# Banded attention with a masked maximum in one DVE operation, and a pre-scaled input from the seventh tile on

**Profiler page.** The page is one execution under the profiler, slowest core; times in us unless marked ns, Lnnn a source line. Parts: engine busy times, 40 slices in busy tenths (PEclk is TensorE's granted clock), DMA queues, the critical chain, the costliest instruction groups (busy, mean ns, idle before and its releaser), DMA issues.

```text
span 2689.3 us, 33793 instructions
## 1 busy us (share of the span) xinstructions
PE 2652.8 (99%) x12651; PEld 2134.0 (79%) x12666; DVE 1610.2 (60%) x2396; ACT 1026.8 (38%) x1326; POOL 393.0 (15%) x114
## 2 busy tenths in 40 slices
PE   8999999999999999999999999999999999999998
PEld 6667888888866678888888788888888888888886
DVE  4467211204987886569999899899434444444444
ACT  4465322214345654333222455555422222222223
POOL 0001455542000002443444100000000000000000
PEclk9999999999999999999999999999999999999999
DMA  4112222222211112232433355446565555555552
GB/s 182 48 48 79 94 94 94 98 95 105 97 63 48 48 63 94 103 117 102 150 147 148 118 211 225 182 186 242 199 215 189 198 197 195 187 187 193 198 198 97
DMA packets 120584, 372.08 MB, mean 138 GB/s; under 512 B 6976, under 2 KB 72640, under 8 KB 91584
## 3 DMA queue, kind: packets, MB, share of 16 engines
q1 hardware_dynamic: 117968, 333.74, 35.2%
q10 hardware_dynamic: 2016, 35.33, 3.4%
q0 software_dynamic: 528, 2.10, 0.2%
HBM read 301.93 MB, written 69.21 MB: 138 GB/s over the span
## 4 chain that ended last, share of the span: by engine, by line
PE 84%; DVE 13%; issue 2%; ACT 1%; DMA 0%; DVEq 0%; POOL 0%; POOLq 0%; ACTq 0%
PE ps L1023 26%; PE ps L1025 25%; PE ps L1024 25%; PE ps L1531 2%; DVE cand_t L2140 1%; DVE z L1889 1%; DVE cand_t L2136 1%; PE ps L1312 1%; DVE sel L2142 1%; DVE topi L2102 1%; DVE topi L2112 1%; DVE sc L2105 1%; DVE sel L2145 1%; DVE bpos L2102 1%; DVE bpos L2112 1%
## 5 line engine op out<-in xcount | busy, mean ns | idle before, releaser
L1023 PE MATMUL ps<-hh,wh 128*128 128x512 f32 x1968 | 786.6, 400 | 8.5 <-DVE wl L1625 8.5
L1025 PE MATMUL ps<-hh,wl 128*128 128x512 f32 x1968 | 769.6, 391 | 0.0
L1024 PE MATMUL ps<-hl,wh 128*128 128x512 f32 x1968 | 768.2, 390 | 0.0
L525 ACT ACTIVATE wh<-raw 128x2048 fp32r<-128x2048 f32 x217 | 414.8, 1912 | 764.6 <-PE ps L1025 763.7
L2169 DVE TENSOR_TENSOR wl<-raw,wh 128x2048 fp32r<-128x2048 f32 x101 | 231.3, 2290 | 432.2 <-ACT wh L525 432.2
L1023 PEld LDWEIGHTS ps<-hh,wh 128*128 128x128 f32 x1968 | 370.8, 188 | 98.9 <-issue 16.8
L1025 PEld LDWEIGHTS ps<-hh,wl 128*128 128x128 f32 x1968 | 370.8, 188 | 80.0
L1024 PEld LDWEIGHTS ps<-hl,wh 128*128 128x128 f32 x1968 | 371.4, 189 | 76.5 <-issue 2.9
L1023 PE MATMUL ps<-gah,wh 128*128 128x512 f32 x1024 | 398.3, 389 | 0.0
L1024 PE MATMUL ps<-gal,wh 128*128 128x512 f32 x1024 | 398.3, 389 | 0.0
L1025 PE MATMUL ps<-gah,wl 128*128 128x512 f32 x1024 | 398.3, 389 | 0.0
(11 more groups left out here) (260 smaller groups left out, 3054.1 us busy)
## 6 DMA issues: line engine op xcount, KB each, us to landing
raw<-in_w_slots SPq DMA_DIRECT2D x217, 1024.0 KB, 4.8
a_spill<-ast SPq DMA_DIRECT2D x64, 512.0 KB, 2.6
gate_table<-stage ACTq DMA_DIRECT2D x8, 4096.0 KB, 13.0
at<-a_spill SPq DMA_DIRECT2D x64, 512.0 KB, 5.7
tt<-gate_table SPq DMA_DIRECT2D x64, 512.0 KB, 6.7
xT<-in_x SPq DMA_DIRECT2D x4, 512.0 KB, 7.6
bt<-in_rel_tiles POOLq DMA_DIRECT2D x1, 2048.0 KB, 10.9
out<-pf SPq DMA_DIRECT2D x5, 256.0 KB, 2.9
```

The source lines that it names most:

```text
L525: act.activation(wh[:, b, :], raw[:, b, :], ACT.Copy).then_inc(sem("w_hi"), 1)
L1023: nc.tensor.matmul(bank, whi, xhi, start=start, stop=False)
L1024: nc.tensor.matmul(bank, whi, xlo, start=False, stop=False)
L1025: return nc.tensor.matmul(bank, wlo, xhi, start=False, stop=stop)
```

**Starting point.**

| what | value |
|---|---|
| time, median of 3 runs | 2691.21 us (2690.07 to 2691.4) |
| profiled execution, its own time | 2691.09 us |
| its span | 2689.3 us |
| PE busy | 2652.8 us (99%) |
| DVE busy | 1610.2 us (60%) |
| ACT busy | 1026.8 us (38%) |
| GpSimd busy | 393.0 us (15%) |
| DVE busy in 680 to 740 us | 60.0 of 60 us |
| DVE busy in 780 to 860 and in 860 to 940 us | 61.56 and 70.14 of 80 us |
| PE busy in 780 to 860 and in 860 to 940 us | 74.51 and 78.58 of 80 us |

**Computes.**

```python
def swa_sink_attention(q, k, v, sinks):          # 16 query heads, 2 key heads, width 64
    ...
    s = jnp.einsum("bnqhgd,bnkhd->bnhgqk", qb, kb) * (HEAD_DIM ** -0.5)   # blocks of 128 x 256
    mask = in_window[None] & not_pad
    s = jnp.where(mask[None, :, None, None], s, NEG)
    m = jnp.maximum(jnp.max(s, axis=-1, keepdims=True), sk)
    e = jnp.exp(s - m)
    p = e / (jnp.sum(e, axis=-1, keepdims=True) + jnp.exp(sk - m))
    o = jnp.einsum("bnhgqk,bnkhd->bnqhgd", p, vb)

def second_block(...):
    h = rmsnorm_2(x, norm1_g[l])
    z = h @ w_in[l] + b_in[l]                    # 42 tiles of 128 columns
    glu_val, glu_gate, q, k, v, g_conv, g_attn = jnp.split(z, ...)
    conv_out = conformer_conv(glu_val, glu_gate, ...)      # 31 taps
    q = rope(q, positions); k = rope(k, positions)         # [t1*cos - t2*sin, t2*cos + t1*sin]
    attn_out = swa_sink_attention(q, k, v, sinks) @ w_attn_o[l]
    merged = sigmoid(g_conv) * conv_out + sigmoid(g_attn) * attn_out
    x = x + merged @ w_out[l]
    ...
```

**Patch.** The score bank of a step (both heads in one bank, alternating by step) becomes two banks, one per head. The mask matmul goes; one DVE tensor_tensor_reduce per head adds the mask, scales, writes the negated scores to SBUF and accumulates their minimum with the sink as start. The exponentials read SBUF instead of PSUM. The value products alternate between banks 6 and 7. The rotary half swap is done by four DMAs per tile issued by GpSimd instead of a matmul. Behind the fourth tile DVE and ACT write the input again, times gain and norm factor; tiles from the seventh on use it, and ACT evicts them from PSUM straight, with bias. The taps of the convolution ahead of the beats are placed anew. Tiles 4 and 5, and 6 and 7, are interleaved piece by piece.

```diff
+RAW_TILES = 6
@@ GpSimd
-            pool.tensor_copy(ident16[:, :], ident).then_inc(sem("msk"), 1)
...
-            for e in range(2):
-                pool.tensor_copy(msk16[:, e, :], msk[:, :]).then_inc(sem("msk"), 1)
...
+            def swap_halves(tile, count):
+
+                pool.wait_ge(sem("ev_in2"), ORDER2.index(tile) + 1)
+                if count == 1:
+                    pool.wait_ge(sem("rk"), 1)
+                elif count > 1:
+                    pool.wait_ge(sem("sw_q"), count - 1)
+                for to in range(0, P, HD // 2):
+                    of = to + HD // 2 if to % HD == 0 else to - HD // 2
+                    pool.dma_start(swapped[to:to + HD // 2, :], u_tile(tile)[of:of + HD // 2, :]).then_inc(sem("swap_in"), 16)
+
+            swap_halves(K2, 0)
+            for p in range(SWA_PAIRS):
+                swap_halves(Q2 + p, p + 1)
@@ ScalarE
-                act.wait_ge(sem("sw_m"), n + 1)
-                if n >= 2:
-                    act.wait_ge(sem("sw_t"), n - 1)
+                act.wait_ge(sem("sw_m"), 2 * n + 2)
                 for e in range(2):
-                    act.activation(spr[:, n % 2, e, c:], ps[:, 3 + n % 2, 2 * P * e + c:2 * P * e + 2 * P], ACT.Exp,
-                                   bias=st[:, 2 + e:3 + e], scale=SCALE, accum_out=st[:, 6 + e:7 + e]
-                                   ).then_inc(sem("sw_e"), 1)
+                    act.activation(spr[:, n % 2, e, c:], spr[:, n % 2, e, c:], ACT.Exp, bias=st[:, 2 + e:3 + e], scale=-1.0,
+                                   accum_out=st[:, 6 + e:7 + e]).then_inc(sem("sw_e"), 1)
...
-                act.activation(u_tile(Q2 + p), ps[:, 6, :], ACT.Copy).then_inc(sem("sw_y"), 1)
+                act.activation(u_tile(Q2 + p), ps[:, 6 + p % 2, :], ACT.Copy).then_inc(sem("sw_y"), 1)
...
-                act.wait_ge(sem("ev_ps"), t + 1)
-                act.activation(u_tile(z), u_tile(z), ACT.Sigmoid if GATE <= z < Q2 else ACT.Identity, bias=v("b_in", z)
+                if t < RAW_TILES:
+                    act.wait_ge(sem("ev_ps"), t + 1)
+                else:
+                    tile_done(act, "in2", t // 2, t % 2)
+                act.activation(u_tile(z), u_tile(z) if t < RAW_TILES else ps[:, IN2_BANKS[t], :],
+                               ACT.Sigmoid if GATE <= z < Q2 else ACT.Identity, bias=v("b_in", z)
                                ).then_inc(sem("ev_in2"), 1)
+
+            def scaled_high(k):
+
+                act.wait_ge(sem("xn"), k + 1)
+                if k < KD - 1:
+                    act.wait_ge(sem("xn_free"), k + 1)
+                else:
+                    tile_done(act, "in2", (RAW_TILES - 1) // 2, 1)
+                act.activation(hh[:, k, :], sqb[:, k % 2, :], ACT.Copy).then_inc(sem("xn_h"), 1)
...
+                if t == RAW_TILES - 1:
+                    for k in range(KD):
+                        scaled_high(k)
@@ TensorE
-            def halves(tile, count):
...
-                nc.tensor.matmul(ps[:, 7, :], rot, u_tile(tile), start=True, stop=True).then_inc(sem("rq_mm"), 1)
...
-                    nc.tensor.matmul(bank[:, :, c:], ident16[:, :], msk16[:, :, c:], start=True, stop=True)
-                nc.tensor.matmul(bank[:, e, c:], z2[h, Q2 + p, i * P:i * P + P],
-                                 kdup[h, kv, (i - 1) * P + c:(i + 1) * P], start=False, stop=True,
-                                 skip_group_check=True).then_inc(sem("sw_sc" if e else "sw_sc0"), 1)
+                pe.wait_ge(sem("sw_q"), p + 1)
+                if n:
+                    pe.wait_ge(sem("sw_m"), 2 * n)
+                for e in range(2):
+                    h = slice(HD * e, HD * e + HD)
+                    last = nc.tensor.matmul(ps[:, 3 + e, c:2 * P], z2[h, Q2 + p, i * P:i * P + P],
+                                            kdup[h, kv, (i - 1) * P + c:(i + 1) * P], start=True, stop=True)
+                last.then_inc(sem("sw_sc"), 1)
...
             def beat(n):
                 if n < SWA_STEPS:
-                    scores(n, 0)
+                    scores(n)
                 if 0 <= n - 2 < SWA_STEPS:
                     turn(n - 2)
-                if n < SWA_STEPS:
-                    scores(n, 1)
                 if 0 <= n - 3 < SWA_STEPS:
                     values(n - 3)
-                if n % NT == 0 and n // NT + 1 < SWA_PAIRS:
-                    halves(Q2 + n // NT + 1, n // NT + 2)
@@ VectorE
+            def scaled_x():
+
+                for k in range(KD + 1):
+                    if k < KD:
+                        if k >= 2:
+                            dve.wait_ge(sem("xn_l"), k - 1)
+                        dve.scalar_tensor_tensor(sqb[:, k % 2, :], xT[:, k, :], v("norm1", k), rs, ALU.mult, ALU.mult
+                                                 ).then_inc(sem("xn"), 1)
+                    if k:
+                        dve.wait_ge(sem("xn_h"), k)
+                        dve.tensor_tensor(hl[:, k - 1, :], sqb[:, (k - 1) % 2, :], hh[:, k - 1, :].bitcast(F32), ALU.subtract
+                                          ).then_inc(sem("xn_l"), 1)
...
-                dve.wait_ge(sem("rq_mm"), count + 1)
-                dve.tensor_tensor(rope_a, ps[:, 7, :], csin[:, 1, :], ALU.mult).then_inc(sem("rp_1"), 1)
+                dve.wait_ge(sem("swap_in"), 64 * count + 64)
+                dve.tensor_tensor(swapped, swapped, csin[:, 1, :], ALU.mult).then_inc(sem("rp_1"), 1)
...
-                dve.tensor_reduce(st[:, 0:2], both, AX_X, ALU.max, negate=True).then_inc(sem("sw_x"), 1)
+                if n >= 2:
+                    dve.wait_ge(sem("sw_t"), n - 1)
+                for e in range(2):
+                    dve.tensor_tensor_reduce(spr[:, n % 2, e, c:], ps[:, 3 + e, c:2 * P], msk[:, c:], -SCALE,
+                                             nsink[:, 2 * p + e:2 * p + e + 1], ALU.add, ALU.min,
+                                             accum_out=st[:, 2 + e:3 + e]).then_inc(sem("sw_m"), 1)
                 taps(1)
-                dve.wait_ge(sem("sw_x"), n + 1)
-                dve.scalar_tensor_tensor(st[:, 2:4], st[:, 0:2], SCALE, nsink[:, 2 * p:2 * p + 2], ALU.mult, ALU.min
-                                         ).then_inc(sem("sw_m"), 1)
...
             def beat(n):
+                taps(1)
                 if 0 <= n - 1 < SWA_STEPS:
                     shares(n - 1)
                 if n < SWA_STEPS:
-                    largest(n)
+                    masked(n)
...
-                taps(2)
+                taps(1)
...
-                scaled_out(t - 1)
-                if 5 <= t < 19:
+                if t <= RAW_TILES:
+                    scaled_out(t - 1)
+                if RAW_TILES <= t < BEAT_TILE0:
                     taps(7 if t % 2 else 5)
-                elif 19 <= t < BEAT_TILE0:
-                    taps(4)
                 if t % 2 == 0 and t < Z2_TILES:
                     weight_low(g0 + t // 2 + 1)
+                if t == 4:
+                    scaled_x()
```

More of the change, by code:

```diff
@@ L8 @@
 F32R = mybir.dt.float32r
-BF16 = mybir.dt.bfloat16
 F16 = mybir.dt.float16
@@ L145 @@
 assert N_SLOTS % 2 == 0 and US % 2 == 0
-CST = ["ident", "mean", "iota", "blk64", "negtri", "negone", "rot", "upper"]
+CST = ["ident", "mean", "iota", "blk64", "negtri", "negone", "upper"]
 VECS = [("attn_norm", 8), ("ffn_norm", 8), ("norm1", 8), ("norm2", 8), ("final", 8), ("out_norm", 8),
@@ L192, in build @@
         vec = sb("vec", [P, NVEC])
-        ident, mean, iota, blk64, negtri, negone, rot, upper = (cst[:, i, :] for i in range(len(CST)))
+        ident, mean, iota, blk64, negtri, negone, upper = (cst[:, i, :] for i in range(len(CST)))
         def v(name, i=0, n=1):
@@ L248, in build @@
         csin = esb("csin", [P, 2, S], stack=two)
-        ident16 = esb("ident16", [P, P], BF16, stack=two)
-        msk16 = esb("msk16", [P, 2, 2 * P], BF16, stack=two)
+        msk = esb("msk", [P, 2 * P], stack=two)
         sstat = esb("sstat", [P, 2, 16], stack=two)
         nsink = esb("nsink", [P, 2 * SWA_PAIRS], stack=two)
-        pos_in = ExitStack()
-        msk = esb("msk", [P, 2 * P], stack=pos_in)
-        pos_in.close()
         kdup = esb("kdup", [P, 2, S], stack=two)
         spr, spt = (x.rearrange("p r (e n) -> p r e n", e=2) for x in (tmp[:, :, :], sqb[:, :, :]))
-        rope_a = lnb[:, 0, :]
+        swapped = lnb[:, 0, :]
         two.close()
@@ L482, in _ @@
             lows(FIRST["down"] + 2, FIRST["in2"])
-            pool.tensor_copy(ident16[:, :], ident).then_inc(sem("msk"), 1)
             pool.memset(msk[:, :], 0.0).then_inc(sem("msk"), 1)
-            pool.wait_ge(sem("msk"), 2)
+            pool.wait_ge(sem("msk"), 1)
             pool.affine_select(out=msk[:, :], in_=msk[:, :], pattern=[[1, 2 * P]], compare_op=ALU.is_gt, fill=NEG,
                                base=0, channel_multiplier=-1).then_inc(sem("msk"), 1)
-            pool.wait_ge(sem("msk"), 3)
+            pool.wait_ge(sem("msk"), 2)
```

(83 more changed lines are left out.)

**After the run.** Run time went down by 1.2%.

| what | before | after |
|---|---|---|
| time, median | 2690.65 us (2690.07 to 2691.4) | 2658.31 us (2658.19 to 2658.43) |
| ratio to before, with its 95% interval | | 0.9879 (0.9864 to 0.9895) |
| span of the profiled execution | 2689.3 us | 2656.4 us |
| first beat to last beat of the attention | 206.7 us | 176.7 us |
| there: added to the dense stream by its 35 interruptions | 90.9 us | 66.2 us |

The kernel is 32.3 us faster, almost twice the 17 us that were forecast, and outside the range. The rows on the beats and on what is "there" are read from PE's timeline: an interruption is the distance between the last dense matmul before a beat's work and the first behind it, less the 0.23 us of an undisturbed pair. 30.0 us of the 32.9 us by which the spans differ lie between the first beat and the last.

The account below looks back on a forecast made before the run. The prediction took PE to set the end, with DVE following closely. About 28 us taken from PE, less 2, 2.5, 3 and 3 us given back, made 17 us less: 2674 us, range 2662 to 2688.

Parts of the forecast that it names:

- second score: In each attention step, the second head's score matmul waits 0.17 us to issue; back to back in separate banks this goes.
- mask matmul: In each attention step, PE's matmul that adds the mask takes the first 0.32 us; removing it saves that.
- rotation matmuls: PE's matmuls for the rotary half swap, 9.9 us in the profile, go: 9 us saved.
- second output bank: With a second bank for the value products, PE's 4.5 us wait for heads_out goes.
- later low part of the weights of tile 8: DVE's scaled-input passes move the weight low of tiles 8 and 9 from about 680 to 687 us: 2 us lost.
- the query's rotation ahead of the first step: Before the first attention step, seven convolution taps in place of four delay the query's rotation: 2.5 us lost.
- DVE's and ACT's pace in the beats: In the attention steps, DVE needs about 5.4 us, as much as the shortened PE step: 3 us of new waits.
- tail of the convolution: PE already waits 2.9 us for the convolution's end, which comes later against a faster PE: 3 us lost.
- 0.45 us saved in each attention step: Without the mask and issue wait, scores back to back in separate banks, each PE step shortens by 0.45 us, 14 in all.
- DVE's relief: DVE loses 36 evictions of 0.684 us; it was still forecast to need about 5.4 us per attention step.
- the two masked maxima: DVE's two passes over 256 columns per step should cost 0.84 us, about what the old reduction and its follower take.

**Why the prediction was wrong.**

The main cause of the measured 32.3 us: the two heads' score matmuls of an attention step now run back to back and, as they lie in different rows of the array, at the same time, and DVE and ACT were relieved enough that PE could make use of the shorter step. Setting the two scores apart again cost 12.5 us. Leaving them back to back but in the same rows cost 8.5 us, of which some 3 us in the profile were a lower clock and not the step itself. With the old eviction of the input's tiles by DVE the new attention took 2674.8 us, 16.5 us more than the changed kernel, and with a single output bank it took 8.2 us more. These prices overlap: the first, the third and the fourth add to 37 us.

Point by point, over the four steps of a pair of heads, whose undisturbed interruptions of the dense stream (by which attention steps cut into the run of large matmuls, without waits) summed to 10.59 us and sum to 6.96 us, and over eight pairs:

| term | forecast | in the traces |
|---|---|---|
| second score (back to back, and side by side) | 4 us with its issue wait | 2.26 us a pair, 18.1 us |
| mask matmul | 10 us | 0.80 us a pair, 6.4 us |
| rotation matmuls | 9 us | 0.57 us, and 0.3 us more behind it, for each of 7 in the beats; some 0.8 us for each of 2 ahead of them: 7.7 us |
| second output bank | 4.5 us | 4.5 us of wait, 2.9 us of clock |
| later low part of the weights of tile 8 | -2 us | -1.3 us |
| the query's rotation ahead of the first step | -2.5 us | -2.0 us |
| DVE's and ACT's pace in the beats | -3 us | -6.5 us |
| tail of the convolution | -3 us | 0 |
| sum (time saved) | 17 us | 30 us; 1.8 us more at a wait for the router's selection, far behind the beats. The profiled spans differ by 32.9 us, so about 1 us is not placed |

PE's timeline of the kernel before, behind the longest wait for ACT's copy:

```profile
808.83 0.44 PE L1336 MATMUL ps<-sqb,z 128*64 128x128 f32 x4 [2.68 <-ACT z L811]
...
810.14 0.63 PE L1025 MATMUL ps<-hh,wl 128*128 128x512 f32 x1
810.57 0.63 PE L1023 MATMUL ps<-hh,wh 128*128 128x512 f32 x1
```

- **The step that failed: 0.45 us saved in each attention step.** It counted the mask matmul and the issue wait ahead of the second score, and kept the second head's passes at full price. Measured, a step saves 0.77 us beside the rotation. With both heads in the same rows the pair of scores took 1.06 us, in different rows 0.64 us, as long as one head alone. Of the 0.61 us that a full step lost when its two scores were set apart again, these are 0.42 us, which the forecast left out; the other 0.19 us are about the issue wait of 0.17 us that it had. The Trainium skill, in "TensorE: Matmul & The Clock Gate", Part 3 on packing small matmuls, says that small matmuls can run concurrently in the same array when each has its own tiles of it. These traces agree: the two heads' passes start 0.01 us apart in different rows, and 0.22 us or more apart in the same rows. The kernel before had its heads in the same two halves of the rows already, but in one bank, with a wait and the transposes between them. The Trainium skill, in "TensorEngine Tiling (Array Packing)", Restrictions and Gotchas, says that different row tiles cannot access the same PSUM bank at once, by which the two score banks are part of the gain; no run here had both heads back to back in one bank.
- **The mask was priced too high.** The 0.32 us from the mask's start to the score's were taken whole, but without it the score's own issue gap grew from 0.23 to 0.32 us, so a step shrank by 0.23 us. Taken out of the kernel before by itself, the mask moved the time by a ratio of 0.9992 (0.9982 to 1.0001).
- **The second bank was priced by its wait alone.** The second bank for the value products took away 4.5 us of waiting for ACT's copy of a finished pair of heads. The kernel before ran its dense matmuls at 0.43 instead of 0.23 us for about 3 us behind two of these waits, as in the lines above (granted clock 0.73 and 0.66 as the mean of stretches of 5 us, which lie partly at the lower of the two levels, 1.2 GHz, and partly at 2.4 GHz). With one bank in the changed kernel that wait was 8.1 us and the time 8.2 us more.
- **DVE's relief was entered as a cost only.** The forecast gave DVE 5.4 us for a step, as long as PE's; measured, a beat takes 5.05 us (176.7 us for 35) and DVE is busy for 4.6 to 4.7 us of it, so it is close behind PE but has room. The 0.84 us for the two masked maxima were right (0.80 measured). But the forecast didn't ask what the beats would be with the 20 evictions still in them. The scaled input alone gained 5.9 us and the new attention alone 15.9 us, and both together 32.3 us: 10.5 us appear only when both are there. In the kernel before, DVE waited for PE's scores for 24.1 us, so relief looked useless, yet PE waited for ACT's copy of the finished heads, and ACT waited 18.3 us for DVE's evictions.
- **A cost that didn't come: 3 us at the convolution's tail.** PE's wait for it stayed at 2.9 us. DVE was early at the end of the beats, where it waited 8.6 us for ACT.
- **What held:** that PE's interruptions are what is saved; the rotation at 9 us (7.7 us in the traces); the waits ahead of the first score and for tile 8's weights within a microsecond. The DMAs of the half swap landed in 1.9 us and no wait of DVE for them shows.

**What to carry to other kernels.**

When small matmuls with half the contraction rows are put back to back in different rows and banks, ask which of them will then run side by side, and price the pair by one of them. Compare interruptions of the same kind only, since the gap ahead of a matmul changes with what stands before it. Where two engines take nearly the same time for a step, price a change that shortens one together with the change that relieves the other: here the two alone gained 15.9 and 5.9 us, and together 32.3 us.

**What the runs showed of the hardware.**

- Two fp32 matmuls with 64 contraction rows each, in different rows of the array and different banks, took together what one takes (0.64 us for 256 columns to the next operation, against 1.06 us in the same rows). Each has two passes, and the passes of the two start 0.01 us apart.
- A wait of 2.7 us on PE in the kernel before and one of 3.3 us in the kernel with one output bank were followed, about a microsecond after it resumed, by some 3 us at the lower clock, dense matmuls 0.43 us apart instead of 0.23 us. Waits of up to 2.6 us in the changed kernel's beats were not, and the clock stayed at 1.00 there; but in the kernel with the old input one of 2.5 us was, and in the kernel before one of 1.4 us. The very wait of 2.6 us ahead of the first score, after which the changed kernel kept its clock, was followed by some 3 us at the lower clock with the two scores set apart, and by about twice that with both heads in the same rows, where already the first work behind it was slow (1.13 us from the scores to the next operation, and 0.64 us for scores of the same size later in that kernel). The length of one wait alone doesn't tell it.
